# Two layers of gated mixing, attention and product-key experts: four query weight chunks get a place of their own over the spent V half

**Profiler page.** One profiled execution on the slowest core, in us unless ns is written; L12 is line 12 of the kernel. 1 busy time (PEld: TensorE's weight loads), 2 busy tenths in 40 slices (PEclk: granted clock), 3 DMA queues, 4 the chain that ended last, 5 costly groups with the idle time before them and its releaser, 6 DMA issues.

```text
span 705.5 us, 7173 instructions; the slowest of 8 cores (651.7 to 705.5 us)
## 1 busy us (share of the span) xinstructions
PE 584.6 (83%) x2112; PEld 284.5 (40%) x2112; DVE 530.3 (75%) x1261; ACT 206.0 (29%) x450; POOL 324.5 (46%) x273
## 2 busy tenths in 40 slices
PE   7999999995999999787786877978994776657777
PEld 4677777774555544232222322322652231101111
DVE  5487799978968798786968878765425869887665
ACT  5586788642121313020020202102331121202002
POOL 4333443225444465364654445854315346655440
PEclk9999999998899999999999999999997798777669
DMA  8999999999999999999999999999999999999996
GB/s 250 289 374 396 422 409 353 382 334 331 425 418 422 420 423 420 421 421 421 422 422 421 421 420 421 420 422 416 421 419 367 397 354 407 422 421 422 421 422 244
DMA packets 44325, 279.26 MB, mean 396 GB/s; under 512 B 6080, under 2 KB 6592, under 8 KB 12928
## 3 DMA queue, kind: packets, MB, share of 16 engines
q0 software_dynamic: 36944, 261.37, 90.8%
q1 hardware_dynamic: 7344, 17.45, 7.6%
HBM read 279.59 MB, written 0.26 MB: 397 GB/s over the span
## 4 chain that ended last, share of the span: by engine, by line
DMA 31%; PE 27%; DVE 25%; issue 9%; ACT 3%; SPq 2%; POOL 1%; another core or an unknown queue 1%; POOLq 0%; DVEq 0%; ACTq 0%
DMA uv<-experts,expert 21%; PE ps L1583 11%; DVE gain L1073 7%; DMA ws_rows<-ws_rows 4%; DMA uv<-experts,expert_uv 4%; DVE w_lo L852 4%; PE ps L1461 2%; PE ps L1504 2%; PE ps L1589 2%; DVE diag L1100 2%; DMA raw<-stream 2%; PE ps L1412 1%; PE ps L1868 1%; PE ps L1353 1%
## 5 line engine op out<-in xcount | busy, mean ns | idle before, releaser
L550 POOL DMA_INDIRECT uv<-experts,expert x187 | 232.4, 1243 | 230.5 <-PE ps L1583 127.2
L1583 PE MATMUL ps<-uv,diag 128*128 128x512 f32 x516 | 247.6, 614 | 50.6 <-DVE diag L1100 47.8
L1073 DVE CUSTOM_DVE_ANT_0 gain<-uv,h_sb 128x1024 f32<-128x1024 f32 x192 | 234.7, 1222 | 41.7 <-DMA uv<-experts,expert 41.0
L1583 PEld LDWEIGHTS ps<-uv,diag 128*128 128x128 f32 x516 | 91.5, 191 | 188.5 <-DVE diag L1100 114.6
L652 ACT ACTIVATE act_v<-dot 128x1 f32<-128x1 f32 x193 | 39.0, 202 | 350.0 <-DVE dot L1073 344.4
L1589 PE MATMUL ps<-uv,diag 128*64 128x512 f32 x256 | 91.8, 809 | 50.8 <-DVE diag L1100 48.7
L524 POOL DMA_INDIRECT raw<-pairs,pair_row x57 | 70.7, 1240 | 113.7 <-DVE w_lo L852 47.5
L852 DVE TENSOR_TENSOR w_lo<-raw,w_hi 128x1024 fp32r<-128x1024 f32 x72 | 84.8, 1219 | 21.2 <-ACT w_hi L600 21.0
L600 ACT ACTIVATE w_hi<-raw 128x1024 fp32r<-128x1024 f32 x72 | 75.1, 1057 | 28.7 <-PE ps L1355 15.2
L1100 DVE TENSOR_SCALAR diag<-ident,act_v,gate 128x128 f32<-128x128 f32 x128 | 45.4, 355 | 34.6 <-ACT act_v L652 33.5
L1589 PEld LDWEIGHTS ps<-uv,diag 128*64 128x64 f32 x256 | 15.2, 162 | 120.5 <-DVE diag L1100 112.8
(11 more groups left out here) (264 smaller groups left out, 585.2 us busy)
## 6 DMA issues: line engine op xcount, KB each, us to landing
raw<-stream SPq DMA_DIRECT2D x10, 512.0 KB, 10.8
gb<-ln_gb SPq DMA_DIRECT2D x8, 384.0 KB
uv<-experts,expert POOLq DMA_INDIRECT x187
keys<-keys SPq DMA_DIRECT2D x2, 1024.0 KB, 9.2
bias_bc<-bias_rows SPq DMA_DIRECT2D x4, 256.0 KB, 20.7
raw<-pairs,pair_row POOLq DMA_INDIRECT x57, 12.5
ws_rows<-ws_rows SPq DMA_DIRECT2D x1, 768.0 KB
x_sb<-x_win SPq DMA_DIRECT2D x1, 512.0 KB, 4.2
```

Source lines behind the costliest of these rows:

```text
L550: pool.indirect_dma_start(uv[:, n % UV, :], None, a[f"experts{layer}"], bass.IndirectOffsetOnAxis(expert[:, col:col + 1], 0), bounds_check ...
L1073: nc.vector.tensor_tensor_reduce(gain[:], uv[:, r, 0:D], rows_of, 1.0, 0.0, ALU.mult, ALU.add, dot[:, s:s + 1]).then_inc(dot_done, 1)
L1583: mm = nc.tensor.matmul(ps[:, ACC + half, :], diag[:, at_diag, :], uv[:, r, D + half * HALF:D + (half + 1) * HALF], start=s == 0, stop=last)
```

**Timings so far.**

| | us |
|---|---|
| three executions | 705.58, 707.95, 709.54 |
| median | 707.95 |
| span of the profiled execution, slowest core (core 0) | 705.5 |
| fastest and slowest span of the 8 cores | 651.7, 705.5 |

**Computes.**

```python
def gmlp_mixer(h, w_in, b_in, ln_g, ln_b, w_s, b_s, w_out, b_out):
    z = gelu(h @ w_in + b_in)
    u, v = split(z)                              # 3072 columns each
    v = layernorm(v, ln_g, ln_b)
    sv = einsum("gij,bnjgc->bnigc", masked(w_s), v) + b_s
    return (u * sv) @ w_out + b_out

def peer_ffn(h, w_query, b_query, sub_keys, u_table, v_table):
    q = (h @ w_query + b_query)                  # 8 heads x 2 halves x 128
    scores = q . sub_keys                        # 128 keys for each half
    expert, gate = top16 of the sums of both halves' top 16, softmax
    act = gelu(h . u_table[expert]) * gate
    return sum over experts of act * v_table[expert]

def reference(x, ...):
    for layer in range(2):
        x = x + (gmlp_mixer, swa_mixer)[layer](rmsnorm(x))
        x = x + peer_ffn(rmsnorm(x), ...)
    return rmsnorm(x)
```

**Patch.** The chunks 72 to 75, which are the weights of the first two query units of layer 0, get a buffer `first_q` of their own, over the two slots of `uv` that now lie over `v_win` (the halves change places for that, and the slots are counted from the third on). They are loaded when `sv_done` has its last count, behind the pair that takes the place of output chunk 57. All later chunks move up by four places in the ring, so that 42 pairs instead of 40 are issued ahead of layer 0's gathers and 15 instead of 17 behind them. The gathers into the two slots concerned wait for the four chunks to be used.

```diff
@@ -83,11 +83,16 @@
 RAW = 18
 FIRST = 10
 
+EARLY_AT = AT_Q[0]
+EARLY = 2 * PER_HEAD
+EARLY_BEHIND = AT_OUT + 10
+
 PAIRS_AFTER = 6
 PRESETS_AT = 8
 CLEAR_LATER = 14
 PAIRS_IN = (CHUNKS - FIRST) // 2
-PAIRS_EARLY = (HELD_BACK - FIRST) // 2
+PAIRS_EARLY = (SPLITS + RAW + EARLY - FIRST) // 2
+PAIRS_FREE = (HELD_BACK + RAW - FIRST) // 2
 RING = 5
 AHEAD = 4
 
...
@@ -303,10 +309,11 @@
         e1 = cursor[0]
         w_hi, w_lo = within(e0 + 32 * KB, e1, ("w_hi", [P, RING, D], F32R), ("w_lo", [P, RING, D], F32R))
         uv, = within(e0, e1, ("uv", [P, UV, 2 * D], F32))
-        u_sb, v_win, v_ext = within(e0, e0 + 32 * KB, ("u_sb", [P, SG], F32), ("v_win", [P, SG], F32),
-                                    ("v_ext", [P, V_HALF], F32))
+        v_win, v_ext, u_sb = within(e0, e0 + 32 * KB, ("v_win", [P, SG], F32), ("v_ext", [P, V_HALF], F32),
+                                    ("u_sb", [P, SG], F32))
+        first_q, = within(e0, e0 + UV_FROM * 8 * KB, ("first_q", [P, EARLY, D], F32))
         x_ext, h_ext, bias_rows, xT, ext_rstd, ext_ssq = within(
-            e0, e0 + 12 * KB, ("x_ext", [P, HALF], F32), ("h_ext", [P, HALF], F32),
+            e0 + 18 * KB, e0 + 30 * KB, ("x_ext", [P, HALF], F32), ("h_ext", [P, HALF], F32),
             ("bias_rows", [P, HALF], F32), ("xT", [P, DC, P], F32),
             ("ext_rstd", [P, EXT], F32), ("ext_ssq", [P, 1], F32))
         tail, = within(e0 + 30 * KB, e0 + 32 * KB, ("tail", [P, HALF], F32))
...
@@ -412,7 +420,23 @@
         def slot_place(layer, s):
 
             n = SLOT0[layer] + s
-            return n % UV, n // UV + 1
+            return (n + UV_FROM) % UV, n // UV + 1
+
+        def uv_at(n):
+
+            return (n + UV_FROM) % UV
+
+        def place(n):
+
+            return n if n < EARLY_AT else n - EARLY
+
+        def is_early(n):
+
+            return EARLY_AT <= n < EARLY_AT + EARLY
+
+        def chunk(n):
+
+            return first_q[:, n - EARLY_AT, :] if is_early(n) else raw[:, place(n) % RAW, :]
 
 
         HT_AFTER = {N_FFN0: HALVES, N_MIX1: 2 * HALVES, N_FFN1: 2 * HALVES + 2}
...
@@ -425,8 +449,10 @@
 
             if n < FIRST:
                 eng.wait_ge(raw_in[n], DONE)
+            elif is_early(n):
+                eng.wait_ge(early_in[(n - EARLY_AT) // 2], DONE)
             else:
-                eng.wait_ge(pair_in[n % RAW // 2], DONE * ((n - FIRST) // RAW + 1))
+                eng.wait_ge(pair_in[place(n) % RAW // 2], DONE * ((place(n) - FIRST) // RAW + 1))
 
         block = ctx.enter_context(nc.Block())
 
...
@@ -499,13 +525,13 @@
 
                 def v_half(i):
                     n = SLOT0[layer] + slots[i]
-                    pool.indirect_dma_start(uv[:, n % UV, D:2 * D], None, rows, bass.IndirectOffsetOnAxis(
-                        expert_uv[:, i, 1:2], 0), bounds_check=2 * EXPERTS - 1, oob_is_err=False).then_inc(uv_in[n % UV], DONE)
+                    pool.indirect_dma_start(uv[:, uv_at(n), D:2 * D], None, rows, bass.IndirectOffsetOnAxis(
+                        expert_uv[:, i, 1:2], 0), bounds_check=2 * EXPERTS - 1, oob_is_err=False).then_inc(uv_in[uv_at(n)], DONE)
 
                 for i, s in enumerate(slots):
                     n = SLOT0[layer] + s
                     pool.wait_ge(slot_done, n - UV + 1)
-                    pool.indirect_dma_start(uv[:, n % UV, 0:D], None, rows, bass.IndirectOffsetOnAxis(
+                    pool.indirect_dma_start(uv[:, uv_at(n), 0:D], None, rows, bass.IndirectOffsetOnAxis(
                         expert_uv[:, i, 0:1], 0), bounds_check=2 * EXPERTS - 1, oob_is_err=False).then_inc(last_u_in[i], DONE)
                     if i:
                         v_half(i - 1)
...
@@ -514,17 +540,29 @@
             def pair(k):
 
                 n = FIRST + 2 * k
-                held = n + 1 - RAW
+                if is_early(n):
+
+                    pool.wait_ge(sv_done, SG_GROUPS)
+                    at = n - EARLY_AT
+                    pool.indirect_dma_start(first_q[:, at:at + 2, :].rearrange("p a d -> p (a d)"), None, a["pairs"],
+                                            bass.IndirectOffsetOnAxis(pair_row[:, k:k + 1], 0),
+                                            bounds_check=PAIRS_IN * P - 1, oob_is_err=False).then_inc(
+                        early_in[at // 2], DONE)
+                    return
+                to = place(n) % RAW
+                held = place(n) + 1 - RAW
+                if held >= EARLY_AT:
+                    held += EARLY
                 if AT_U <= held < SPLITS:
 
                     pool.wait_ge(lo_done, held + 1)
                 elif held >= 0:
 
                     pool.wait_ge(pe_done, held + 1)
-                pool.indirect_dma_start(raw[:, n % RAW:n % RAW + 2, :].rearrange("p a d -> p (a d)"), None, a["pairs"],
+                pool.indirect_dma_start(raw[:, to:to + 2, :].rearrange("p a d -> p (a d)"), None, a["pairs"],
                                         bass.IndirectOffsetOnAxis(pair_row[:, k:k + 1], 0),
                                         bounds_check=PAIRS_IN * P - 1, oob_is_err=False).then_inc(
-                    pair_in[n % RAW // 2], DONE)
+                    pair_in[to // 2], DONE)
 
             def gather(layer, s):
                 n = SLOT0[layer] + s
...
@@ -544,11 +582,14 @@
                 if s >= UV:
 
                     pool.wait_ge(slot_done, n - UV + 1)
-                elif layer == 1 and n % UV == UV - 1:
+                elif layer == 0 and uv_at(n) < UV_FROM:
+
+                    pool.wait_ge(pe_done, EARLY_AT + EARLY)
+                elif layer == 1 and uv_at(n) == UV - 1:
 
                     pool.wait_ge(own_mm, HALVES)
-                pool.indirect_dma_start(uv[:, n % UV, :], None, a[f"experts{layer}"], bass.IndirectOffsetOnAxis(
-                    expert[:, col:col + 1], 0), bounds_check=EXPERTS - 1, oob_is_err=False).then_inc(uv_in[n % UV], DONE)
+                pool.indirect_dma_start(uv[:, uv_at(n), :], None, a[f"experts{layer}"], bass.IndirectOffsetOnAxis(
+                    expert[:, col:col + 1], 0), bounds_check=EXPERTS - 1, oob_is_err=False).then_inc(uv_in[uv_at(n)], DONE)
 
             pool.memset(ones[:], 1.0).then_inc(consts_set, 1)
             pool.memset(eps[:], EPS).then_inc(consts_set, 1)
...
@@ -565,18 +606,21 @@
             pool.wait_ge(pair_row_done, 1)
             pool.wait_ge(pool_cleared, RAW - FIRST)
             pool.wait_ge(raw_in[PAIRS_AFTER], DONE)
+            early = [(EARLY_AT + i - FIRST) // 2 for i in range(0, EARLY, 2)]
             for k in range(PAIRS_EARLY):
-                pair(k)
-
-            pair(PAIRS_EARLY)
+                if k not in early:
+                    pair(k)
+                if FIRST + 2 * k == EARLY_BEHIND + RAW + EARLY - 2:
+                    for early_k in early:
+                        pair(early_k)
 
             for s in range(SLOTS[0] - SPLIT):
                 gather(0, s)
             gather_halves(0)
 
-            for k in range(PAIRS_EARLY + 1, PAIRS_IN):
+            for k in range(PAIRS_EARLY, PAIRS_IN):
                 pair(k)
-                if k == PAIRS_EARLY + RAW // 2 - 1:
+                if k == PAIRS_FREE - 1:
 
                     pool.wait_ge(dot_done, SLOTS[0])
                     pool.dma_start(gain[:, 0:QUARTER], a["ffn1_q"]).then_inc(gain1_in, DONE)
...
@@ -597,7 +641,7 @@
                 elif n >= RING:
 
                     act.wait_ge(pe_done, n - RING + 1)
-                nc.scalar.activation(w_hi[:, n % RING, :], raw[:, n % RAW, :], ACT.Copy).then_inc(hi_done, 1)
+                nc.scalar.activation(w_hi[:, n % RING, :], chunk(n), ACT.Copy).then_inc(hi_done, 1)
 
             def norm_stats(k, n_added):
                 for half in range(HALVES):
...
@@ -849,7 +893,7 @@
                 if n >= SPLITS:
                     return
                 dve.wait_ge(hi_done, n + 1)
-                nc.vector.tensor_tensor(w_lo[:, n % RING, :], raw[:, n % RAW, :], w_hi[:, n % RING, :].bitcast(F32),
+                nc.vector.tensor_tensor(w_lo[:, n % RING, :], chunk(n), w_hi[:, n % RING, :].bitcast(F32),
                                         ALU.subtract).then_inc(lo_done, 1)
 
             def norm_rstd(k, n_sum):
...
```

More of the change, by code:

```diff
@@ L103 @@
 UV = 9
+UV_FROM = 2
 DIAGS = 4
@@ L367, in build @@
         pair_in = [sem(f"pair_in{s}") for s in range(RAW // 2)]
+        early_in = [sem(f"early_in{s}") for s in range(EARLY // 2)]
         x_in = [sem("x_in_win"), sem("x_in_ext")]
@@ L1388, in ext_products @@
                     for j in range(2):
-                        mm = nc.tensor.matmul(ext_to(j, bank), hT_ext[:, c, :], raw[:, n % RAW, ext_cut(j, i)],
+                        mm = nc.tensor.matmul(ext_to(j, bank), hT_ext[:, c, :], chunk(n)[:, ext_cut(j, i)],
                                               start=c == 0 and n < PRESET * PER_GROUP,
@@ L1412, in quarters @@
                     mm = nc.tensor.matmul(ps[j * OWN:(j + 1) * OWN, bank, 0:QUARTER], l,
```

(12 more changed lines are left out.)

**Forecast.** It took matmuls and VectorE to bound the stretch before layer 0's gathers, and transfers the gathers. Its sum, 2.4 us less what is hidden, 0 to 4 us slower, gave 709.5 us, between 704.5 and 714.5.

**After the run.** About level: a run takes 0.40% more time than it did.

The changed kernel took 710.15 us as the median of 20 executions, the kernel before 708.45 us in the same rounds; the ratio is 1.0040 (95% interval 1.0021 to 1.0058), so the change costs 0.4%, some 2.8 us (1.5 to 4.1 by the interval). The ratio, unlike the medians, leaves disturbed executions out.

The account below looks back on a forecast made before the run.

Parts of the forecast that it names:

- The term of the moved bytes: Ahead of layer 0's gathers: four chunks, 2.1 MB, take 4.9 us; idle share takes 2.5, the rest delays layer 0 2.4 us.
- what might swallow everything: Ahead of layer 0's gathers: low bandwidth may hide more room, 30 us at 323 GB/s instead of 424, worth 7 us.
- The term of the wait: Near 136.6 us: early pairs wait for the last mixing matmul, holding the 131.4 us pair; queue may be dry 1 to 2 us.
- nothing is gained between the layers: Between the layers: transfers are full, but the chain runs through matmuls and no weight chunk ends a wait; counted as nothing.
- The strongest way to the other side: Before layer 1's first experts: the 9.6 us stall is a transfer held in full queues and shrinks by 4.9 us, some 703 us.

**Why the prediction was right in its time and wrong in its reasons.**

**The outcome.** The change costs 0.4% (ratio 1.0040, interval 1.0021 to 1.0058), because it asks for 2.1 MB more ahead of layer 0's expert gathers and in the same stretch makes GpSimd stand 9.3 us at a wait, in which the DMA queue runs dry and 1.6 MB are not moved. The stretch had room for either, not for both: 3.2 us worth of bytes are left over when the gathers begin, the gathers are bound by the transfers from there to their end, and the stage's last transfer lands 3.7 us later. With the four chunks issued behind three more pairs (at 139.4 instead of 137.8 us, when the mixing is done) and all else as in the change, the ratio was 1.0003 (0.9982 to 1.0025); with the wait and without the moved bytes it was 0.9994 (0.9969 to 1.0018); with a wait of 16.1 us and the moved bytes 1.0118 (1.0081 to 1.0155).

**The forecast.** It gave 709.5 us in 704.5 to 714.5, as 0 to 4 us slower, with half the chance on no change beyond 0.5%. The time was 710.15 us and the cost 2.8 us. The time fell inside the range by luck: the term that carried the sum cost nothing by itself, and the term that decided was named and then left out of the sum.

**The term of the moved bytes, 2.4 us, was wrong.** It took the room ahead of the gathers to be the idle share of the DMA engines, 2.5 us in 30 us, so that 2.4 of 4.9 us would be left over. With the chunks issued three pairs later, so that nothing waited, 2.14 MB more went through in the 50 us around that stretch, all of what was asked for, and the stage was 0.3 us longer, not 2.4. The busy share hid the room: on core 0 it stood at 0.87 at only 280 GB/s from 150 to 160 us and at 0.91 at 310 GB/s in the next 10 us, while the gathers run at 421 GB/s with a share of 1.01 (last two columns, share and GB/s):

```profile
150.00:160.00 10.00, 9.91 (x65) 8.58 (x64) 5.58 (x11) 3.03 (x6) 1.68 (x2) 1.00 0.87 280
```

The prediction named the low rate as what might swallow everything (323 instead of 424 GB/s over 30 us, worth 7 us), and that was the right way to count.

The Trainium skill, on the page DMA: Bandwidth & Descriptors, section Issuing engines are not separate DMA queues, says that transfers started by different engines share the same 16 DMA engines and interleave. This trace agrees: from 160 to 170 us in the kernel before, the queue of GpSimd's loads took 45.6% of the time of the 16 engines and the queue of the small tables that SyncE starts 45.4%; with the four chunks issued three pairs later it was 51.2% and 49.9%, which is all of it.

**The term of the wait, 1 to 2 us, was too small, stood outside the sum, and was the deciding one.** The prediction saw that the pair issued at 131.4 us would stand behind the early ones and that the queue might run dry; its sum, 2.4 us less what is hidden, has no term for that. It did run dry: 80 GB/s from 135 to 140 us where 386 were moved before, and 1.6 MB fewer from 120 to 140 us, 3.8 us at 421 GB/s. What the prediction missed is that the two terms draw on the same room. Each alone was free (0.3 us longer with the bytes, 0.3 us shorter with the same wait of 9.3 us); together they exceed it.

The Trainium skill, on the page PSUM — Partial Sum Buffer, section Engine vs sequencer instructions, says that the queues of ScalarE, VectorE and GpSimd are strictly first in, first out. This trace agrees: GpSimd issued nothing from 128.5 us until the mixing was done, though the places of the next two pairs were free by 131.4 and 133.7 us in the kernel before.

**That nothing is gained between the layers was right.** The forecast counted zero, since the chain there ran through matmuls and no weight chunk ended a wait. With 2.1 MB left out there and nothing else changed, the ratio was 1.0000 (0.9974 to 1.0026), and the freed time showed as DMA idle time, a share of 0.76 instead of 1.02 from 520 to 530 us. The first gather of layer 1 starts when its indices are there, on core 0 at 531.0 us in the kernel before, and by 532 us the queue was nearly drained even with all its bytes (down to 82 GB/s over 0.4 us).

**The strongest way to the other side did not come about.** It held that a stall of 9.6 us ahead of layer 1's first experts would shrink with the emptier queues, to about 703 us. That stall was in the profile before on one working core of four, where that stretch took 58.3 us; on the other three it took 52.9 to 54.0 us, and after the change 52.4 to 54.1 us on all four, and in the four other kernels it was 52.8 to 54.2 us on every core. A row that one core has and its equals lack is no basis for a gain of the kernel. What held ScalarE there was not tried and stays open: its scores were finished by TensorE some 5 us before it read them, and the queue of instruction loads moved one packet in that window. The Trainium skill, on the page Runtime: NRT & Kernel Launch, section Instruction fetch mechanics, says that each engine's sequencer fetches its next block of instructions by a DMA queue of its own; no run here shows that this was the cause.

**What is not explained.** In the profile after the change two of the working cores came to the end of the mixing layer 4.1 and 5.7 us later than in the one before. In the three kernels that keep the new layout but move the wait or the bytes the same mark lay between 152.4 and 155.4 us; with the old layout it lay between 152.8 and 154.1 us in the kernel before and between 152.4 and 155.9 us in the one that loads 2.1 MB less between the layers. These two cores span 708.3 and 710.8 us in that profile, and 706.0 and 706.6 us in the median of the executions. So it looks like scatter of one execution, but no run was made for it.

**What to carry to other kernels.**

A load whose place comes free late should not stand in an in-order issue queue ahead of loads whose places come free earlier: put it behind all of these. Count the room of a stretch in bytes against the best rate the same queue reaches, not by the DMA busy share, and charge every term of the change against that one room; two costs that are free one by one may not be so together, as here (0.3 us, -0.3 us, and 3.7 us for both). Before taking bytes out of a stretch, look whether a wait in the chain there ends on a transfer: here none did, and 2.1 MB less were worth nothing.

**What the runs showed of the hardware.**

The DMA busy share was not a measure of spare bandwidth: from 150 to 160 us on core 0 the engines moved 280 GB/s at a share of 0.87, of which small tables took 0.21 for 0.37 MB, and with the four chunks issued three pairs later they moved 416 GB/s there. The tables were not dropped for it: from 120 to 170 us they moved 4.0 MB in both kernels, and the pairs and gathers 15.3 MB instead of 13.1. A queue fed by 1 MB pairs was dry about 8 us after the last issue (127.3 us, with the rate down to 80 GB/s from 135 us; with the wait from 121 us on, the last issue was at 119.9 us and the rate 54 GB/s from 127.5 us), while gaps of 4.5 and 2.3 us between issues, as the kernel before has them there, left it at 386 to 388 GB/s.
